# A relative-position bias table written to device memory once per query row, with keys in forward order

## The chip, the cores and the metric

The kernel runs on one core of one Trainium2 chip. A core has five engines that run side by side: TensorE (PE, matrix multiplies), VectorE (DVE), ScalarE (ACT), GpSimd (POOL) and SyncE (SP), which here only starts transfers. Transfers are carried by 16 DMA engines that all queues share. The metric is the device time of one execution in microseconds (us); lower is better.

## The reference, cut to what matters

A two-layer transformer over one sequence of 256 tokens with a model width of 2048, all in float32. Layer 0 mixes tokens by a local attention with 16 heads and by a gated linear recurrence, layer 1 by another attention; each layer ends in an MLP of width 8192. The change is in the attention of layer 0:

```python
def swa_sink_attention(q, k, v, sinks, rel_bias):      # q blocks of 128 queries, 256 keys each
    ...
    logits = jnp.einsum('bnqhgd,bnshd->bnhgqs', qb, kb, ...) * (HEAD_DIM_A ** -0.5)
    rel = (sj[None, :] - HIST) - qi[:, None]            # key minus query position, -255 .. 127
    bias = rel_bias[t5_bucket(rel)]                     # 32 buckets x 16 heads, looked up by distance
    ...
    logits = jnp.where(valid, logits + bias, -jnp.inf)  # window of whole 64-token chunks
    m = jnp.maximum(jnp.max(logits, axis=-1, keepdims=True), sink)
    p = jnp.exp(logits - m)
    w = p / (jnp.sum(p, axis=-1, keepdims=True) + jnp.exp(sink - m))
    out = jnp.einsum('bnhgqs,bnshd->bnqhgd', w, vb)
```

For one head the bias of query q and key k depends on k - q alone, so a 128 x 256 tile of it is one vector of 384 numbers, seen from a start that moves by one from row to row.

## The kernel before

**The bulk of the work.** Every projection is cut into "quads" of 512 output columns; a quad is eight places, a place is one weight block of 512 rows by 256 columns (512 KB). For each place SP starts one load (`load_quad`, L338) into one of four `raw` slots, ACT makes the high part (`split_hi`, L348), DVE the low part (`split_lo`, L355), and PE runs 16 matmuls (`pe_sub`, L376). ACT and DVE work three places ahead of PE (`AHEAD = 3`), and the load of a place is started as soon as the place four before it has been split, so a load is started seven places before PE uses it.

**Keys.** Other stages are hung into this stream by a number, the key: eight per quad, one per place. A stage with key 12 runs in each engine's program behind place 4 of quad 1. The order in each engine's queue is thus written out by hand, and an engine that waits in a hung-in stage holds back its part of the weight stream. `SWA_FIRST = (12, 22, 33, 45)` gives the first key of each of the four head groups g of the local attention (4 heads in each); for g = 0: query-key products on PE at key 12 (`swa_qk_pe`, L837, L840), the bias added by DVE at key 13 (`swa_bias_dve`, L856) and the row maximum behind it (`swa_max_dve`), exponentials on ACT from key 15 (`swa_exp_act`, L882), the division on POOL (`swa_norm_pool`, L898), transposes on PE at key 20 (`swa_tr_pe`).

**The start.** SP loads `x` and the first weights alternately (`start_sync`); ACT loads small parameters and the 32 x 16 bias table; PE transposes the norm weights, the bias table (L687) and then `x` (`x_pe_pair`, L678); DVE copies the results out (`start_dve`, L746 for the bias table). POOL (`start_pool`) then spreads the 32 buckets of the 16 heads to `rel_vec`, 16 partitions x 384 (L610, 31 copies), writes it to device memory (`rel_dram`, 16 x 384, L612), adds up squares for the first norm (L618, L620), clears `k_pad` (L625) and `gate_w` (L628) and loads the gate weights (L633). The gate weights are first used by PE at L978.

**The bias tiles.** `bias_pool` (L656) reads, for each head group, 128 rows x 4 heads x 256 numbers back from `rel_dram` into `bias`, where row p starts one number behind row p - 1. `rel_vec` holds the distances from +127 down to -256 and the keys lie in reverse order in `kv_t` (L1091). POOL waits for the read, masks two corners (L661, L662) and signals `bias_ready`, for which DVE waits in `swa_bias_dve`. Groups 0 and 1 are fetched one behind the other before POOL's first share of the attention, groups 2 and 3 later.

Of the kernel before, what the change touches and what calls it, by code (L numbers as in the profile page):

```python
# [36 lines left out]
P = 128  # L37
# [58 lines left out]
def build(nc, x, rel_bias, norm_mix, even_w_in, even_conv_w, even_conv_b, even_gate_a_w, even_gate_a_b,  # L96
# [7 lines left out]
    NB, HA = rel_bias.shape  # L104
# [22 lines left out]
    with ctx:  # L127
# [30 lines left out]
        sinks = sb("sinks", [P, HA])  # L158
# [26 lines left out]
        rel_rows, start_at = carve(start_at, [P])  # L185
# [25 lines left out]
        rel_dram = nc.dram_tensor("rel_dram", [HA, REL], F32, kind="Internal").ap()  # L211
# [31 lines left out]
        rel_zero, rel_t = sem("rel_zero"), sem("rel_t")  # L243
# [333 lines left out]
        def start_sync(sp):  # L577
# [8 lines left out]
            sp.dma_start(sinks[:], even_sinks[0].partition_broadcast(P)).then_inc(sink_in, 16)  # L586

        def start_act_loads(act):
            act.dma_start(prow[32:64, 0], norm_mlp.rearrange("l (t p) -> (l t) p", p=P)).then_inc(norm_in, 16)
            act.dma_start(prow[64:80, 0], final_norm.rearrange("(t p) -> t p", p=P)).then_inc(norm_in, 16)  # L590
            act.wait_ge(rel_zero, 1)
            act.dma_start(rel_rows[0:NB, 0:HA], rel_bias).then_inc(rel_in, 16)

        def start_pool(pool):
# [13 lines left out]
            pool.wait_ge(rel_t, 1)  # L608
# [3 lines left out]
            pool.dma_start(rel_dram, rel_vec[0:HA]).then_inc(rel_out, 16)  # L612
# [13 lines left out]

            pool.wait_ge(kpad_zero, 2)
# [7 lines left out]
        RANGES = bucket_ranges(range(P - 1, P - 1 - REL, -1))  # L635
# [11 lines left out]
        def bias_pool(pool, g):  # L647

            if g < 2:
                pool.wait_ge(x_pe, KT // 2)  # L650
            else:
                pool.wait_ge(swa_lg, 3 * (g - 1))
            pool.wait_ge(rel_out, 16)

            src = bass.AP(rel_dram.tensor, rel_dram.offset + 4 * g * REL, [[1, P], [REL, 4], [1, 2 * P]])
            pool.dma_start(bias[:, g % 2], src).then_inc(bias_in[g % 2], 16)  # L656
            pool.wait_ge(bias_in[g % 2], 16 * (g // 2 + 1))
            if g >= 2:
                pool.wait_ge(swa_p, 3 * (g - 1))

            pool.memset(bias[0:64, g % 2, :, 0:64], NEG).then_inc(bias_ready, 1)  # L661
            pool.memset(bias[64:128, g % 2, :, 192:256], NEG).then_inc(bias_ready, 1)  # L662
# [19 lines left out]
        def start_pe(pe):  # L682
# [3 lines left out]
            pe.wait_ge(rel_in, 16)  # L686
            nc.tensor.transpose(psum[:, 1, 0:NB], rel_rows[0:NB], ident[0:NB, 0:NB]).then_inc(par_pe, 1)  # L687
# [53 lines left out]
        def start_dve(dve):  # L741
            dve.memset(rel_rows[0:NB], 0.0).then_inc(rel_zero, 1)
            dve.wait_ge(par_pe, 1)
            dve.tensor_copy(pcol[:, 0, 0:80], psum[:, 0, 0:80]).then_inc(par_done, 1)
            dve.wait_ge(par_pe, 2)
            dve.tensor_copy(relT[0:HA], psum[0:HA, 1, 0:NB]).then_inc(rel_t, 1)  # L746
# [18 lines left out]
        def lru_par_dve(dve):  # L765
            dve.wait_ge(par_pe, 3)
# [59 lines left out]
        def swa_qk_pe(pe, g):  # L826
# [9 lines left out]
            for c in range(4):  # L836
                nc.tensor.matmul(psum[:, 4, c * P:(c + 1) * P], q_t[:, g % 2, c // 2, 0:P], k_pad[:, g, c % 2, P:2 * P],  # L837
                                 start=True, stop=True)
# [10 lines left out]
        def swa_bias_dve(dve, g):  # L849
# [5 lines left out]
            for n, src in enumerate((b[:, :, 0:P], b[:, 0:2, :], b[:, 2:4, :])):  # L855
                dve.tensor_tensor(part(lg[:, n], n), part(psum[:, 4 + n], n), src, ALU.add).then_inc(swa_lg, 1)  # L856

        def swa_max_dve(dve, g):
# [7 lines left out]
            if g == 0:  # L866
                dve.wait_ge(sink_in, 16)
            sink = sinks[:, 4 * g:4 * g + 4].unsqueeze(1).to_broadcast([P, 2, 4])

            def rows(n):  # L870
                return smx[:, n].rearrange("p (b c) -> p b c", b=2)

            link("dve", dve, dve.tensor_tensor(rows(1), rows(0), sink, ALU.max))
            link("dve", dve, dve.tensor_scalar(smx[:, 2], smx[:, 1], -1.0, None, ALU.mult))
            dve.tensor_tensor(rows(3), rows(2), sink, ALU.add).then_inc(swa_soft, 1)
# [44 lines left out]
        def swa_av_pe(pe, g):  # L920
            pe.wait_ge(swa_pt, 3 * (g + 1))
            nc.tensor.matmul(psum[:, 6], vdup[:, 1, g], prob_t[:, 0], start=True, stop=True)
# [161 lines left out]
        def even_in_leave(Q):  # L1084
            q = Q - Q_EVEN_IN

            def leave(which, eng, g):
                scale = 1.0
                if q == 0:
                    def dst(i):  # L1090
                        return kv_t[:, i, ::-1]  # L1091
# [353 lines left out]
```

## Time and profile before

| what | value |
|---|---|
| device time, median of 3 runs | 2168.29 us (2167.20 to 2168.43) |
| the profiled execution's own time | 2168.43 us |
| its span in the profile | 2166.6 us |
| PE busy | 2142.5 us (99%) |
| DVE, ACT, POOL busy | 1327.2 us (61%), 1139.7 us (53%), 53.7 us (2%) |
| moved by DMA | 389.68 MB, 180 GB/s on average |

The span runs from the first recorded instruction to the last; the time around it is 1.8 us. The profile names instructions by the line of the kernel that issues them ("L376"), by engine, and by what they write and read. A queue, such as SPq or ACTq, is the side of an engine that issues transfers. "PEclk" is the granted clock of TensorE, 1.00 being the upper of its levels.

### The profile page before, as it was taken

To read this page: it belongs to the slowest core of one execution; us is meant where nothing else is said; L and a number is where in the kernel's file an instruction comes from. 1 tells how busy PE (TensorE), PEld (TensorE's weight loads), DVE (VectorE), ACT (ScalarE), POOL (GpSimd) and SP (SyncE) were. 2 spreads that over 40 slices of the span, in tenths; PEclk is the share of its full clock that TensorE was granted. 3 is DMA by queue.
4 is the path that set the end of the run, shared out by engine and by line. 5 is a ranking of instruction groups with operands and counts; after the bars stand their busy time and mean duration, and the time that the engine had idled before them with its cause. 6 is when DMAs were issued, how large, how long until landed. Compare 5 with 4: busy or idle time off the path is not lost.

```text
span 2166.6 us, 34807 instructions
## 1 busy us (share of the span) xinstructions
PE 2142.5 (99%) x12171; PEld 1859.6 (86%) x12171; DVE 1327.2 (61%) x1875; ACT 1139.7 (53%) x1761; POOL 53.7 (2%) x88
## 2 busy tenths in 40 slices
PE   7999999999999999999999999999999999999998
PEld 6888888888888888888888888888888888888887
DVE  7687776556655655666555554766556556655654
ACT  6578555445544544555444555555445445544554
POOL 5121000000000000000000000000000000000000
PEclk9999999999999999999999999999999999999999
DMA  7454655655656566565655544555666665666553
GB/s 238 147 161 137 197 181 184 194 184 183 188 184 190 182 187 184 184 192 182 189 185 185 179 133 127 182 182 181 193 185 185 188 188 175 193 186 186 180 185 126
DMA packets 387645, 389.68 MB, mean 180 GB/s; under 512 B 12240, under 2 KB 385136, under 8 KB 387568
## 3 DMA queue, kind: packets, MB, share of 16 engines
q1 hardware_dynamic: 386640, 385.98, 57.6%
q0 software_dynamic: 800, 2.65, 0.4%
q8 instruction: 48, 0.79, 0.2%
q14 instruction: 29, 0.24, 0.0%
q10 hardware_dynamic: 128, 0.03, 0.0%
HBM read 386.48 MB, written 2.12 MB: 179 GB/s over the span
## 4 chain that ended last, share of the span: by engine, by line
PE 97%; DVE 1%; ACT 1%; POOL 1%; issue 0%; DMA 0%; ACTq 0%; DVEq 0%; POOLq 0%
PE psum L376 89%; PE psum L403 4%; PE psum L1128 0%; POOL relu_sq L898 0%; PE psum L1154 0%; PE psum L840 0%; PE psum L1170 0%; DVE w_split L355 0%; PE psum L978 0%; DMA mix<-in_rel_bias_dram 0%; PE psum L837 0%; PE psum L1156 0%; PE psum L1172 0%; PE psum L1155 0%; PE psum L1129 0%
## 5 line engine op out<-in xcount | busy, mean ns | idle before, releaser
L355 DVE TENSOR_TENSOR w_split<-raw,w_split 128x1024 fp32r<-128x1024 f32 x728 | 884.8, 1227 | 653.3 <-ACT w_split L348 648.9
L348 ACT ACTIVATE w_split<-raw 128x1024 fp32r<-128x1024 f32 x728 | 762.4, 1056 | 723.9 <-PE psum L376 678.4
L376 PE MATMUL psum<-hg_op,w_split 128*128 128x512 f32 (+1 forms) x6016 | 1074.3, 340 | 1.9 <-DVE hg_op L720 1.9
L376 PEld LDWEIGHTS psum<-hg_op,w_split 128*128 128x128 f32 x6016 | 924.3, 189 | 141.5 <-issue 4.0
L376 PE MATMUL psum<-ff_op,w_split 128*128 128x512 f32 (+1 forms) x5120 | 907.2, 340 | 0.0
L376 PEld LDWEIGHTS psum<-ff_op,w_split 128*128 128x128 f32 x5120 | 785.2, 188 | 117.7
L414 ACT ACTIVATE cross<-psum 128x256 f32<-128x256 f32 x348 | 122.2, 377 | 124.9 <-PE psum L376 124.6
L419 DVE TENSOR_TENSOR total<-psum,cross 128x256 f32<-128x256 f32 x348 | 138.0, 418 | 59.0 <-ACT cross L414 58.9
L480 ACT ACTIVATE relu_sq<-relu_sq 128x256 f32<-128x256 f32 x128 | 52.5, 410 | 82.7 <-DVE relu_sq L487 82.7
L403 PE MATMUL psum<-w_split,hg_op 128*128 128x512 f32 (+1 forms) x512 | 90.7, 340 | 0.0
L403 PEld LDWEIGHTS psum<-w_split,hg_op 128*128 128x128 f32 x512 | 78.5, 188 | 11.8
L490 DVE TENSOR_TENSOR ff_op<-relu_sq,ff_op 128x256 f32 (+1 forms) x128 | 54.5, 426 | 55.5 <-ACT ff_op L481 53.7
L465 DVE TENSOR_TENSOR h<-h,total 128x256 f32 (+1 forms) x160 | 59.9, 416 | 0.0
L481 ACT ACTIVATE ff_op<-relu_sq 128x256 f32 (+1 forms) x128 | 51.4, 402 | 0.0
L487 DVE SCALAR_TENSOR_TENSOR relu_sq<-total,rstd 128x256 f32<-128x256 f32 x128 | 47.9, 416 | 0.0
L424 ACT ACTIVATE relu_sq<-h 128x256 f32<-128x256 f32 (+1 forms) x48 | 19.7, 410 | 31.7 <-DVE h L465 31.7
L434 DVE TENSOR_TENSOR ssq<-ssq,relu_sq 128x256 f32<-128x256 f32 x48 | 20.2, 422 | 14.7 <-ACT hg_op L425 14.7
L425 ACT ACTIVATE hg_op<-h,pcol 128x256 fp32r<-128x256 f32 (+1 forms) x48 | 23.7, 495 | 0.0
L502 DVE SCALAR_TENSOR_TENSOR mix<-total,rstd 128x256 f32<-128x256 f32 x60 | 23.7, 436 | 0.0
L435 DVE SCALAR_TENSOR_TENSOR hg_op<-h,pcol,hg_op 128x256 fp32r<-128x256 f32 (+1 forms) x48 | 23.0, 478 | 0.0
L1146 DVE SCALAR_TENSOR_TENSOR mix<-psum,mix 128x384 f32<-128x384 f32 x16 | 8.9, 557 | 14.4 <-ACT mix L1141 14.4
L898 POOL TENSOR_TENSOR relu_sq<-relu_sq,smx 128x512 f32<-128x512 f32 x12 | 15.5, 1314 | 52.8 <-DVE smx L890 52.8
(154 smaller groups left out, 516.7 us busy)
## 6 DMA issues: line engine op xcount, KB each, us to landing
raw<-in_w_up_dram SPq DMA_DIRECT2D x256, 512.0 KB, 3.9
raw<-in_w_down_dram SPq DMA_DIRECT2D x256, 512.0 KB, 3.6
raw<-in_odd_w_in_dram SPq DMA_DIRECT2D x96, 512.0 KB, 3.5
raw<-in_even_w_in_dram SPq DMA_DIRECT2D x56, 512.0 KB, 4.4
raw<-in_even_w_out_dram SPq DMA_DIRECT2D x32, 512.0 KB, 4.6
raw<-in_odd_w_out_dram SPq DMA_DIRECT2D x32, 512.0 KB, 3.6
mix<-in_x_dram SPq DMA_DIRECT2D x4, 512.0 KB, 7.7
mix<-rel_dram POOLq DMA_DIRECT2D x4, 512.0 KB, 6.3
```

Of the source, the lines that this page charges most:

```text
L348: act.activation(w_hi[:, slot], raw[:, rs], ACT.Copy).then_inc(hi_done, 1)
L355: dve.tensor_tensor(w_lo[:, slot], raw[:, rs], w_hi[:, slot].bitcast(F32), ALU.subtract).then_inc(lo_done, 1)
L376: ins = nc.tensor.matmul(o, l, r, start=(k == 0 and n == 0), stop=(k == KT - 1 and n == 1), skip_group_check=True)
L403: ins = nc.tensor.matmul(o, l, r, start=(k == 0 and n == 0), stop=(k == KT - 1 and n == 1), skip_group_check=True)
L414: act.activation(cross[:, i], psum[:, i, S:2 * S], ACT.Copy).then_inc(cross_done, 1)
L419: dve.tensor_tensor(total[:, i], psum[:, i, 0:S], cross[:, i], ALU.add).then_inc(bank_free, 1)
L425: act.activation(tile(hg_op, n, 0, S), tile(h, n, 0, S), ACT.Copy, scale=pcol[:, 0, one(col + n)]).then_inc(prep_done, 1)
L465: eng.tensor_tensor(dst, dst, total[:, i], ALU.add).then_inc(h_ready, 1)
L480: eng.activation(sq[:, i], relu[:, i], ACT.Square).then_inc(sq_done, 1)
L481: eng.activation(tile(ff_op, n0 + i, 0, S), relu[:, i], ACT.Square).then_inc(sq_done, 1)
L487: eng.scalar_tensor_tensor(relu[:, i], total[:, i], 0.0, rstd, ALU.max, ALU.mult).then_inc(relu_done, 1)
L490: eng.tensor_tensor(tile(ff_op, n0 + i, S, 2 * S), sq[:, i], tile(ff_op, n0 + i, 0, S).bitcast(F32), ALU.subtract).then_inc(ff_ready, 1)
```

## The change

It changes how the bias tiles are made, and drops the reversal of the keys.

- `rel_dram` becomes 16 x 128 x 384: each of the 16 vectors of 384 numbers is written 128 times. POOL starts four such writes, one for every four heads, behind the clearing of `k_pad`, in the place of the one write ahead of the sums of squares. `bias_pool` waits for all four. Row p of a tile is then read from copy p, with a step of 383 numbers from row to row.
- The distances run upward from -255, the keys are kept in forward order, and the masks and the key and value halves change places accordingly.
- The bias table is loaded with heads on partitions by the transfer itself (512 numbers of 4 bytes, each by itself) instead of being transposed by PE and copied by DVE.
- `sinks` is laid out with a copy per query block, loaded by two transfers of 128 x 16 numbers in rows of four, so that three small DVE operations read it without a broadcast.

```diff
--- before.py
+++ after.py
@@ -101,7 +101,7 @@
     CHUNKS = DFF // D
-    NB, HA = rel_bias.shape
+    HA = rel_bias.shape[1]
     LW = even_conv_w.shape[2]
@@ -155,7 +155,7 @@
         lam = sb("lam", [P, 4, NL])
-        sinks = sb("sinks", [P, HA])
+        sinks = sb("sinks", [P, HA // 4, 2, 4])
         mix = sb("mix", [P, MIX])
@@ -182,7 +182,6 @@
         prow, start_at = carve(start_at, [2, P])
-        rel_rows, start_at = carve(start_at, [P])
         hs, at = carve(at, [NL, S])
@@ -208,7 +207,7 @@
 
-        rel_dram = nc.dram_tensor("rel_dram", [HA, REL], F32, kind="Internal").ap()
+        rel_dram = nc.dram_tensor("rel_dram", [HA, P, REL], F32, kind="Internal").ap()
 
@@ -240,7 +239,6 @@
         rel_in = sem("rel_in")
-        rel_zero, rel_t = sem("rel_zero"), sem("rel_t")
         rel_out = sem("rel_out")
@@ -583,13 +581,15 @@
                 sp.dma_start(prow[at_row:at_row + NL, 1], v[0].rearrange("(t p) -> t p", p=P)).then_inc(lru_in, 16)
-            sp.dma_start(sinks[:], even_sinks[0].partition_broadcast(P)).then_inc(sink_in, 16)
+            sk = even_sinks[0].rearrange("(g c) -> g c", c=4)
+            for tb in range(2):
+                sp.dma_start(sinks[:, :, tb, :], sk.partition_broadcast(P)).then_inc(sink_in, 16)
 
...
             act.dma_start(prow[64:80, 0], final_norm.rearrange("(t p) -> t p", p=P)).then_inc(norm_in, 16)
-            act.wait_ge(rel_zero, 1)
-            act.dma_start(rel_rows[0:NB, 0:HA], rel_bias).then_inc(rel_in, 16)
+            with nc.allow_non_contiguous_dma(reason="the small bias table, head on partition"):
+                act.dma_start(relT[0:HA], rel_bias.rearrange("b h -> h b")).then_inc(rel_in, 16)
 
@@ -605,11 +605,10 @@
 
-            pool.wait_ge(rel_t, 1)
+            pool.wait_ge(rel_in, 16)
             for b, r0, r1 in RANGES:
...
             pool.wait_ge(pool_seq, 2 + len(RANGES))
-            pool.dma_start(rel_dram, rel_vec[0:HA]).then_inc(rel_out, 16)
 
@@ -624,6 +623,9 @@
 
+            for g in range(HA // 4):
+                pool.dma_start(rel_dram[4 * g:4 * g + 4],
+                               rel_vec[4 * g:4 * g + 4].unsqueeze(1).to_broadcast([4, P, REL])).then_inc(rel_out, 16)
             pool.wait_ge(kpad_zero, 2)
@@ -632,7 +634,7 @@
         CONSTS = 4
-        RANGES = bucket_ranges(range(P - 1, P - 1 - REL, -1))
+        RANGES = bucket_ranges(range(-255, REL - 255))
 
@@ -650,16 +652,16 @@
                 pool.wait_ge(swa_lg, 3 * (g - 1))
-            pool.wait_ge(rel_out, 16)
-
-            src = bass.AP(rel_dram.tensor, rel_dram.offset + 4 * g * REL, [[1, P], [REL, 4], [1, 2 * P]])
+            pool.wait_ge(rel_out, 16 * HA // 4)
+
+            src = bass.AP(rel_dram.tensor, rel_dram.offset + 4 * g * P * REL + P - 1, [[REL - 1, P], [P * REL, 4], [1, 2 * P]])
             pool.dma_start(bias[:, g % 2], src).then_inc(bias_in[g % 2], 16)
...
 
-            pool.memset(bias[0:64, g % 2, :, 0:64], NEG).then_inc(bias_ready, 1)
-            pool.memset(bias[64:128, g % 2, :, 192:256], NEG).then_inc(bias_ready, 1)
+            pool.memset(bias[0:64, g % 2, :, 192:256], NEG).then_inc(bias_ready, 1)
+            pool.memset(bias[64:128, g % 2, :, 0:64], NEG).then_inc(bias_ready, 1)
 
@@ -683,8 +685,6 @@
             nc.tensor.transpose(psum[:, 0, 0:80], prow[0:80, 0], ident[0:80, 0:80]).then_inc(par_pe, 1)
-            pe.wait_ge(rel_in, 16)
-            nc.tensor.transpose(psum[:, 1, 0:NB], rel_rows[0:NB], ident[0:NB, 0:NB]).then_inc(par_pe, 1)
             for m in range(4):
@@ -739,11 +739,8 @@
         def start_dve(dve):
-            dve.memset(rel_rows[0:NB], 0.0).then_inc(rel_zero, 1)
             dve.wait_ge(par_pe, 1)
             dve.tensor_copy(pcol[:, 0, 0:80], psum[:, 0, 0:80]).then_inc(par_done, 1)
-            dve.wait_ge(par_pe, 2)
-            dve.tensor_copy(relT[0:HA], psum[0:HA, 1, 0:NB]).then_inc(rel_t, 1)
             x_dve_copy(dve, 0)
@@ -763,7 +760,7 @@
         def lru_par_dve(dve):
-            dve.wait_ge(par_pe, 3)
+            dve.wait_ge(par_pe, 2)
             dve.tensor_copy(pcol[:, 1, 0:8 * NL], psum[:, 5, 0:8 * NL]).then_inc(par_done, 1)
@@ -834,7 +831,7 @@
             for c in range(4):
-                nc.tensor.matmul(psum[:, 4, c * P:(c + 1) * P], q_t[:, g % 2, c // 2, 0:P], k_pad[:, g, c % 2, P:2 * P],
+                nc.tensor.matmul(psum[:, 4, c * P:(c + 1) * P], q_t[:, g % 2, c // 2, 0:P], k_pad[:, g, c % 2, 0:P],
                                  start=True, stop=True)
@@ -852,7 +849,7 @@
             b = bias[:, g % 2]
-            for n, src in enumerate((b[:, :, 0:P], b[:, 0:2, :], b[:, 2:4, :])):
+            for n, src in enumerate((b[:, :, P:2 * P], b[:, 0:2, :], b[:, 2:4, :])):
                 dve.tensor_tensor(part(lg[:, n], n), part(psum[:, 4 + n], n), src, ALU.add).then_inc(swa_lg, 1)
@@ -864,15 +861,11 @@
             if g == 0:
-                dve.wait_ge(sink_in, 16)
-            sink = sinks[:, 4 * g:4 * g + 4].unsqueeze(1).to_broadcast([P, 2, 4])
-
-            def rows(n):
-                return smx[:, n].rearrange("p (b c) -> p b c", b=2)
-
-            link("dve", dve, dve.tensor_tensor(rows(1), rows(0), sink, ALU.max))
+                dve.wait_ge(sink_in, 32)
+            sink = sinks[:, g].rearrange("p b c -> p (b c)")
+            link("dve", dve, dve.tensor_tensor(smx[:, 1], smx[:, 0], sink, ALU.max))
             link("dve", dve, dve.tensor_scalar(smx[:, 2], smx[:, 1], -1.0, None, ALU.mult))
-            dve.tensor_tensor(rows(3), rows(2), sink, ALU.add).then_inc(swa_soft, 1)
+            dve.tensor_tensor(smx[:, 3], smx[:, 2], sink, ALU.add).then_inc(swa_soft, 1)
 
@@ -919,7 +912,7 @@
             pe.wait_ge(swa_pt, 3 * (g + 1))
-            nc.tensor.matmul(psum[:, 6], vdup[:, 1, g], prob_t[:, 0], start=True, stop=True)
+            nc.tensor.matmul(psum[:, 6], vdup[:, 0, g], prob_t[:, 0], start=True, stop=True)
             nc.tensor.matmul(psum[:, 7], vdup[:, 0, g], prob_t[:, 1], start=True, stop=False)
@@ -1088,7 +1081,7 @@
                     def dst(i):
-                        return kv_t[:, i, ::-1]
+                        return kv_t[:, i]
                 elif q <= 2:
```

## Rows read from the trace of the kernel before

**Rows 1.** The page: busy time, and two DMA queues (packets, MB, share of 16 engines).
```profile
PE 2142.5 (99%) x12171; PEld 1859.6 (86%) x12171; DVE 1327.2 (61%) x1875; ACT 1139.7 (53%) x1761; POOL 53.7 (2%) x88
...
q1 hardware_dynamic: 386640, 385.98, 57.6%
q0 software_dynamic: 800, 2.65, 0.4%
```

**Rows 2.** Waits of PE: us in total, times, longest us.
```profile
PE psum L685 <- DMA mix<-in_final_norm_dram: 5.6, 1, 5.6
...
PE psum L837 <- DVE mix L502: 1.0, 1, 1.0
PE psum L687 <- DMA mix<-in_rel_bias_dram: 0.8, 1, 0.8
```

**Rows 3.** Timeline of the start: start us, duration us, what, idle before.
```profile
1.75 0.46 ACTq L592 DMA_DIRECT2D mix<-in_rel_bias_dram  x1
...
6.74 0.31 PE L687 MATMUL psum<-ident,mix 32*128 32x32 f32 x1 [0.78 <-DMA mix<-in_rel_bias_dram]
...
6.98 1.97 PE L678 MATMUL psum<-ident,mix 128*128 128x128 f32 x8
...
7.33 6.16 POOL L610 COPY mix<-mix 16x37 f32<-16x37 f32 x31 [4.92 <-DVE mix L746]
...
13.80 0.69 POOL L612 DMA_DIRECT2D rel_dram<-mix  x1 [0.30 <-POOL mix L610]
```

**Rows 4.** The first load of x alone (L581, issued at 1.27).
```profile
DMA to landing us min/median/max: 5.2/5.2/5.2
```

**Rows 5.** Timeline of POOL, 14 to 48 us.
```profile
14.51 4.16 POOL L618 TENSOR_TENSOR relu_sq<-relu_sq 128x512 f32<-128x512 f32 x3
20.58 1.52 POOL L618 TENSOR_TENSOR relu_sq<-relu_sq 128x512 f32<-128x512 f32 x1 [1.92 <-ACT relu_sq L705]
...
33.77 1.95 POOL L625 MEMSET mix<- 64x1024 f32 x2
...
40.63 0.78 POOL L656 DMA_DIRECT2D mix<-rel_dram  x1
...
47.33 0.31 POOL L662 MEMSET mix<- 64x256 f32 x1
```

**Rows 6.** The page's DMA issues: xcount, KB each, median us to landing.
```profile
mix<-rel_dram POOLq DMA_DIRECT2D x4, 512.0 KB, 6.3
...
rel_dram<-mix POOLq DMA_DIRECT2D x1, 24.0 KB, 4.0
...
sinks<-in_even_sinks_dram SPq DMA_DIRECT2D x1, 8.0 KB, 5.9
```

**Rows 7.** Timeline of DVE and ACT around the first bias addition.
```profile
61.73 1.89 DVE L856 TENSOR_TENSOR relu_sq<-psum,mix 128x512 f32<-128x512 f32 x3 [0.82 <-PE psum L840]
...
65.92 1.22 DVE L355 TENSOR_TENSOR w_split<-raw,w_split 128x1024 fp32r<-128x1024 f32 x1
...
70.34 0.39 ACT L882 ACTIVATE relu_sq<-relu_sq,smx 128x128 f32<-128x128 f32 x1
...
71.88 1.05 ACT L348 ACTIVATE w_split<-raw 128x1024 fp32r<-128x1024 f32 x1
```

**Rows 8.** The chain that ended last, in order of time: start us, duration us, what.
```profile
13.06 4.75 PE psum L376 x16
...
61.69 22.44 PE psum L376 x128
...
85.45 2.78 PE psum L376 x16
```

**Rows 9.** Stretches: us, busy of PE, PEld, DVE, ACT, POOL; PEclk, DMA share, GB/s.
```profile
6.00:13.00 7.00, 4.18 (x17) 3.31 (x17) 4.70 (x10) 4.00 (x7) 5.67 (x29) 1.00 1.07 392
```

**Rows 10.** The weight load (L338) issued at 48.6 us, beside the second bias read.
```profile
DMA to landing us min/median/max: 6.5/6.5/6.5
```

**Rows 11.** The stores of the four reversed key and value tiles (L502, 38 to 48 us).
```profile
L502 DVE SCALAR_TENSOR_TENSOR mix<-total,rstd x4: 415/416/418, 41.3 to 44.4; 128x256 f32<-128x256 f32 x4
```

## The prediction

> **What bounds the kernel.** I began with the busy times. PE is busy for 2142.5 of 2166.6 us [rows 1], so only 24 us lie open in which anything could be won, and a loss must come from PE waiting. The waits of PE say where those 24 us are: the first transpose waits 5.6 us for parameters, others a microsecond or so, and the change touches only the 0.8 us wait for the bias table [rows 2]. Next I read the timeline of the start and of POOL [rows 3 to 5], because the change lives there, and then the place where its product is consumed, DVE's first bias addition [rows 7]. The chain gives the pace: from 61.69 us on, 128 matmuls take 22.44 us, so a place of 16 matmuls takes 2.8 us [rows 8]. A place consumes 512 KB of weights, so the stream needs 524,288 B / 2.8 us = 187 GB/s, while the DMA engines together moved 392 GB/s when they were fullest [rows 9].
>
> **The start.** PE loses the wait of 0.78 us and a transpose of 0.31 us, and DVE a small copy [rows 3]. The next transposes need x, issued at 1.27 us and landed 5.2 us later [rows 4], at 6.47 us; before, they began at 6.98 us. The gain is 0.5 us, if the chain behind takes it over. Against it stands the bias table's new load, 512 numbers of 4 bytes instead of 32 rows. Nothing shows such a load. Only POOL waits for it. POOL now reaches the sums of squares without the write (0.69 us, and 0.3 us of wait), and before, it idled 1.92 us ahead of its fourth sum [rows 3, 5]. The copies take 6.16 us and the first three sums 4.16 us; with about 0.4 us between, they end 10.8 us after the landing, and the fourth starts at 20.58 us. So a landing by 9.8 us, 8 us after the issue at 1.75 us, is free. From below: a load of 512 pieces of 1 KB lands within 6.5 us when it shares the engines [rows 10]. From above: the 128 short rows of `sinks` took 5.9 us [rows 6], four times that is 23.6 us; it would land at 25.4, and POOL and the first norm behind it would be up to 15.6 us late. I take 0, because a count of 512 pieces is nearest to the 512 pieces of a weight load, and that bound lies inside what is free.
>
> **Edits that cost nothing.** The second `sinks` transfer occupies SP for one more issue of about 0.46 us, as that of the bias table did ACT [rows 3]; a weight load is started seven places ahead of its use, which covers it. Its landing is needed at 65 us. The four stores into reversed tiles took 416 ns each, 1.7 us in all [rows 11]; between 0 and that is saved on DVE, which there works ahead of PE, so nothing on the path. The matmuls, masks and the three small DVE operations keep their shapes and counts. The gate weights now land behind the writes, but PE uses them at key 32 at the earliest, 19 places of 2.8 us behind the 61.69 us of key 13 [rows 8], at 115 us. Should they land 45 us later than the write that I take, this cover would be gone too.
>
> **The write, which replaces one of 24 KB.** Four transfers of 4 x 128 x 384 x 4 B = 786 KB, 3.15 MB in all. POOL ends the clearing of `k_pad` at 33.77 + 1.95 = 35.7 us [rows 5]. An issue takes POOL 0.69 to 0.78 us [rows 3, 5], so the last one starts at 37.9 us; the four issues (3 us) delay only the `gate_w` clearing and loads. Behind them POOL waits for all four writes. Let W be the time from the last issue until all have landed, so they are through at T = 37.9 + W. Then comes the same read as before. It was issued at 40.63 us, and the second mask ended at 47.64 us: 7.0 us [rows 5]. The rows are still 1 KB each, so I keep the 7.0.
>
> The bias is ready at T + 7.0. DVE needs it at 61.73 us [rows 7]. Queued behind this wait on DVE are the maximum and the low part of the weights of place 1 of quad 2 (ends at 65.92 + 1.22 = 67.14 us). PE reaches that place four places after 61.69 us, at 72.9 us [rows 8]. So 5.8 us of lateness are covered, by weights that were already split. PE's stall is T + 7.0 - 61.7 - 5.8 = T - 60.5 us. ACT waits too, for the maximum: it started its exponentials at 70.34 us, 4.3 us behind DVE's end of it, and the high part behind them (71.88, for place 3 of quad 2) follows 1.5 us later [rows 7]. With the bias 13.2 us late (below) ACT starts at 66 + 13.2 = 79.2 us, its high part is done at 81.8 and DVE's low part at 83; PE, which resumes at 80.3, wants it two places later, at 85.9. So the stall is paid once.
>
> What is W? No row shows a transfer out of four partitions. Each of the four has a leading dimension of 4, so I give it four DMA engines, with 128 pieces of 1.5 KB (192 KB) for each, and the four transfers their own engines. The nearest rows are POOL's other transfers [rows 6]. The old write had one piece of 1.5 KB for each of 16 engines and took 4.0 us. A bias read has 32 pieces of 1 KB for each and took 6.3 us. From below: (6.3 - 4.0) / 31 = 0.074 us per KB, x 192 + 4.0 = 18.2 us. This is also what capacity gives, 3.15 MB / (392 - 187 GB/s) = 15.3 us, and 4.0. From above: 6.3 / 32 = 0.197 us per KB, x 192 = 37.8 us. I take 30 us, nearer to the upper end, because all engines draw from 16 partitions in one corner of the memory, which the reads that made the low end don't do, and the weights want half of every engine at the same time.
>
> The Trainium skill ("SBUF — State Buffer", section on door 1, the DMA port swizzle) says that four neighbouring partitions share one port and measured 27.6 GB/s on them. By that page, as an estimate, 786 KB takes 28.5 us, with all four in parallel, and the sum below would be 1.5 us less. No run here shows it yet.
>
> **The sum.** T = 37.9 + 30 = 67.9 us; stall 67.9 - 60.5 = 7.4 us. A stall may also cost speed behind it: PE's first 16 weight matmuls after the waiting at the start took 4.75 us, against 2.78 us later [rows 8], at a granted clock of 1.00 in that stretch too. After the wait of 1.0 us at L837 [rows 2] nothing was lost. 7.4 us is nearer to the start's 5.6 us, so I add 2.0 (bounds 0 and 2.0). Span: 2166.6 - 0.5 + 7.4 + 2.0 = 2175.5 us. The profiled execution has 1.8 us around its span (2168.43) and lies 0.1 over the median, so I say 2177.2 us. With both low ends (W = 18.2, T = 56.1, no stall) it would be 2167.8; with W = 37.8, 2185; with the 15.6 us at the start on top, 2200.
>
> **Rivals.**
> 1. *The write is hidden.* With W below 22.6 us T stays under 60.5 us and nothing is left but the 0.5 us of the start: 2167.8 us. For it: capacity is there, as the lower bound shows. Against it: it needs the engines nearly full for 20 us, from 16 partitions.
> 2. *All four transfers on the same four engines.* Then each has 786 KB: 786 KB / 24.5 GB/s (392 / 16) = 32 us alone, and at half that rate beside the weights 64 us. T is then up to 102 us, the stall 41.6, the time 2211 us; and if an engine draws slowly from its partition, four times 30 us gives T = 158 and 2267 us. For it: the leading dimension is 4 each time. Against it: successive transfers may take successive engines, which no row shows. The Trainium skill ("DMA: Bandwidth & Descriptors", rules for kernel authors) says that an outermost dimension below 16 confines a transfer to at most that many engines. No run here shows it so far.
> 3. *The weights starve.* Packets of POOL's queue are 2.65 MB / 800 = 3.3 KB, those of SP's 1.0 KB [rows 1]. If an engine alternates between the queues by packets, weights get 1.0 / 4.3 of 392 = 91 GB/s. A load is started seven places (19.6 us) ahead of use and lands in about 6.5 us [rows 10], so 13 us are covered. Over W = 30 us, 96 GB/s are missing, 2.9 MB or 5.5 places: 15.4 us, 2.4 us more than the cover, and under the 7.4 us of stall above, which contains it. It decides only if weights come at less than 65 GB/s; with none at all PE would lose 17 us (2187 us).
> 4. *Faster.* By more than 0.2% would need over 4.3 us of the 24 open ones; the change touches 1.3 us. It would need the whole start to be paced by the bias table, but x lands at 6.47 us.
>
> **Chances.** 0.2% of this time is 4.3 us, about what a measurement here can tell from no change. The bias late by a stall that costs more than that (my forecast): 0.52. Hidden, or a stall smaller than that: 0.28. Rival 2: 0.12. Rival 3: 0.06. Faster: 0.02. So slower has 0.70. The forecast's own range is 2172.6 to 2187. The range with 8 in 10 starts at the hidden case, 2167, and goes to 2200, into the first half of rival 2; above it lie about 0.1, below it 0.02, and little else is left out at either side.
>
> **What would show each step.** After the change the page must show about 5.8 MB on POOL's queue. The bias read of group 0 (L656) starts near 68 us instead of 40.6, and the chain holds it or its masks. DVE waits some 13 us before the first bias addition, then PE for DVE's low part of the weights, about 7 us, at one place near 70 to 80 us; after that the traces run at a constant distance. PE's first transposes of x start near 6.5 us. Weight loads between 40 and 68 us take well over 6.5 us to land. If L656 starts before 60 us, W was wrong and rival 1 holds; if PE waits several times between 40 and 70 us for ACT's high parts, rival 3; if L656 starts beyond 80 us, rival 2. I am wrong altogether if POOL reaches its fourth sum late.

## The result, and the profile after

The changed kernel takes 2204.95 us (median of 4 runs, 2204.65 to 2206.67) against 2168.28 us (2167.20 to 2168.43): 36.7 us or 1.7% slower, ratio 1.0170, 95% interval 1.0158 to 1.0182. The prediction was 2177.2 us with a range to 2200. The sign was right, the size was not: it lies 4.95 us above the range.

The page of the kernel after: busy time, and the two DMA queues of [rows 1].

```profile
PE 2147.9 (97%) x12170; PEld 1864.1 (85%) x12170; DVE 1328.2 (60%) x1873; ACT 1139.4 (52%) x1761; POOL 59.3 (3%) x91
...
q1 hardware_dynamic: 387552, 385.99, 56.7%
q0 software_dynamic: 3584, 5.79, 2.0%
```

POOL's queue moved 3.1 MB more, as worked out, yet over the whole span that is 2% of the engines' time. Such a share says nothing about a stretch of 45 us. The waits of PE of the kernel after (compare [rows 2]; L374 is the old L376, L834 the old L837, L837 the old L840):

```profile
PE psum L374 <- DVE w_split L353: 18.1, 2, 17.0
PE psum L834 <- DVE mix L500: 13.2, 1, 13.2
PE psum L687 <- DMA mix<-in_final_norm_dram: 5.2, 1, 5.2
PE psum L760 <- DVE h L713: 4.9, 1, 4.9
```

The first two are new and make 30 us. Both name DVE, but DVE waited for ACT and ACT for weights, as the timeline of these engines shows ahead of the longer wait:

```profile
74.21 1.06 ACT L346 ACTIVATE w_split<-raw 128x1024 fp32r<-128x1024 f32 x1 [24.98 <-DMA raw<-in_even_w_in_dram]
75.30 1.23 DVE L353 TENSOR_TENSOR w_split<-raw,w_split 128x1024 fp32r<-128x1024 f32 x1 [24.76 <-ACT w_split L346]
```

The chain of the kernel after, in order of time, shows it (compare [rows 8]):

```profile
12.59 13.86 DMA raw<-in_even_w_in_dram
...
39.42 5.68 PE psum L374 x32
...
47.80 40.82 DMA raw<-in_even_w_in_dram
...
94.25 2.07 PE psum L834 x8
96.32 3.41 PE psum L837 x8
99.73 22.66 PE psum L374 x128
```

Two weight loads stand in it. The one issued at 12.59 us took 13.9 us, the one issued at 47.80 us took 40.8; before, 3.4 to 6.5 us was usual. PE's steady matmuls behind the first norm begin at 39.42 us (before: 34.74), 4.7 us late; the 128 matmuls behind the first query-key products begin at 99.73 us (before: 61.69, [rows 8]), 38.0 us late. From there the distance stays within 0.5 us, up to the 37.7 us by which the span is longer. So there are two losses: 4.7 us at the start and 33.4 us between 39 and 100 us.

POOL's timeline of the kernel after (compare [rows 5]) has the write:

```profile
37.08 1.95 POOL L624 MEMSET mix<- 64x1024 f32 x2
38.98 4.55 POOL L627 DMA_DIRECT2D rel_dram<-mix  x4
...
87.06 0.78 POOL L658 DMA_DIRECT2D mix<-rel_dram  x1 [38.68 <-DMA rel_dram<-mix]
93.17 0.30 POOL L663 MEMSET mix<- 64x256 f32 x1 [5.32 <-DMA mix<-rel_dram]
93.53 0.31 POOL L664 MEMSET mix<- 64x256 f32 x1
```

An issue takes 1.1 us, not 0.7. The last begins at 42.4 us and all is through at T = 87.1 us, so W was 44.6 us. Now the DMA queues in the stretch 48 to 76 us of the kernel after (packets, MB, share of 16 engines):

```profile
q0 software_dynamic: 800, 2.66, 93.1%
q1 hardware_dynamic: 587, 0.59, 6.1%
```

All 16 engines are taken, 93% of their time by POOL's queue. That is 0.931 x 28 x 16 = 417 us of engine time for 2.66 MB, or 241 ns for a piece of 1.5 KB (the gate loads in the same queue are counted in). A weight piece of 1 KB costs 0.061 x 448 us / 587 = 47 ns. And the weights got 0.59 MB in 28 us, 21 GB/s of the 187 they need. In these 28 us each engine took 50 packets of POOL's queue and 37 of SP's. That is not far from one for one, as if the queues took turns by packets, 0.52 us for one of 3.3 KB, 0.05 us for the other; the turns themselves are not seen.

The rest of the 33.4 us is speed. Of the two waits 29.2 us are new (the old L837 waited 1.0). The stretches 65 to 70 and 94 to 100 us of the kernel after (columns as in [rows 9]) and PE's matmuls behind the first wait, from its timeline:

```profile
65.00:70.00 5.00, 0.00 (x0) 0.00 (x0) 0.00 (x0) 0.00 (x0) 0.00 (x0) 0.50 1.02 123
94.00:100.00 6.00, 5.75 (x18) 5.04 (x19) 1.65 (x3) 1.10 (x2) 1.15 (x3) 0.50 0.85 272
```
```profile
76.58 4.44 PE L374 MATMUL psum<-hg_op,w_split 128*128 128x512 f32 x16 [17.04 <-DVE w_split L353]
94.25 2.07 PE L834 MATMUL psum<-mix 128*128 128x128 f32 x8 [13.23 <-DVE mix L500]
```

The granted clock fell to 0.50, the lower level of 1.2 GHz, while PE was idle, and behind each wait PE ran slowly: 16 matmuls in 4.44 us instead of 2.78, the matmuls of L834 in 2.07 instead of 1.16, those of L837 in 3.41 instead of 1.73. Together 4.3 us; 29.2 + 4.3 = 33.5.

### The profile page after: what moved, and what is told of

It is laid out like the page before. It is cut to its first block, busy times and chain, and to the rows that moved or that the text cites. A ratio compares the mean times of both kernels' runs of the same rounds, so it can differ in the third digit from the quotient of the medians.

```text
span 2204.3 us, 34808 instructions
## 1 busy us (share of the span) xinstructions
PE 2147.9 (97%) x12170; PEld 1864.1 (85%) x12170; DVE 1328.2 (60%) x1873; ACT 1139.4 (52%) x1761; POOL 59.3 (3%) x91
## 4 chain that ended last, share of the span: by engine, by line
PE 95%; DMA 2%; ACT 1%; SPq 1%; DVE 0%; POOL 0%; issue 0%; ACTq 0%; DVEq 0%; POOLq 0%
PE psum L374 87%; PE psum L401 4%; DMA raw<-in_even_w_in_dram 2%; PE psum L837 0%; PE psum L1121 0%; POOL relu_sq L891 0%; PE psum L1147 0%; PE psum L1163 0%; PE psum L971 0%; PE psum L834 0%; SPq L579 0%; PE psum L1149 0%; DVE w_split L353 0%; PE psum L1165 0%; PE psum L1148 0%
## 5 line engine op out<-in xcount | busy, mean ns | idle before, releaser
L374 PE MATMUL psum<-hg_op,w_split 128*128 128x512 f32 (+1 forms) x6016 | 1078.0, 341 | 18.4 <-DVE w_split L353 18.1
L374 PEld LDWEIGHTS psum<-hg_op,w_split 128*128 128x128 f32 x6016 | 927.4, 189 | 158.8 <-DVE w_split L353 18.9
L374 PE MATMUL psum<-ff_op,w_split 128*128 128x512 f32 (+1 forms) x5120 | 907.1, 340 | 0.0
L374 PEld LDWEIGHTS psum<-ff_op,w_split 128*128 128x128 f32 x5120 | 785.1, 188 | 117.6
L422 ACT ACTIVATE relu_sq<-h 128x256 f32<-128x256 f32 (+1 forms) x48 | 19.7, 410 | 31.9 <-DVE h L463 31.9
L834 PE MATMUL psum<-mix 128*128 128x128 f32 x32 | 5.3, 319 | 13.3 <-DVE mix L500 13.2
## 6 DMA issues: line engine op xcount, KB each, us to landing
rel_dram<-mix POOLq DMA_DIRECT2D x4, 768.0 KB, 37.7
```

The source lines that it names most:

```text
L374: ins = nc.tensor.matmul(o, l, r, start=(k == 0 and n == 0), stop=(k == KT - 1 and n == 1), skip_group_check=True)
```

## The experiments

Ratios are to the kernel before, run on the same chip beside each group. "Piece" is a run of 1.5 KB of the write; its price is engine time by share, as above. The diffs are cut; "..." stands for what is left out.

**e1: sinks loaded once**, the rest as after.

```diff
...
-            sk = even_sinks[0].rearrange("(g c) -> g c", c=4)
-            for tb in range(2):
-                sp.dma_start(sinks[:, :, tb, :], sk.partition_broadcast(P)).then_inc(sink_in, 16)
+            sp.dma_start(sinks[:], even_sinks[0].partition_broadcast(P)).then_inc(sink_in, 16)
...
```

> The kernel after with sinks loaded once (128 rows of 16 numbers) and read with a broadcast, as before. In the kernel after the two sinks transfers carry 1024 pieces of 16 B on SP's queue just ahead of a weight load that was issued at 12.59 us and took 13.9 us to land, where the same load took 5.4 us before; PE's first norm matmul ends 4.7 us later than before although the first weight matmul came 0.9 us earlier. Theory A (the small sinks pieces hold up SP's queue): that load lands in 5 to 6 us again, the first norm is back at about 34 us or earlier, and the time falls by 4.7 to 5.6 us, to 2199.3 to 2200.3. Theory B (the bias table's 512 pieces of 4 B, or the longer copies on POOL, make the start late): the load still takes about 14 us or POOL ends late, and the time stays within 1 us of 2205.

2200.74 us (ratio 1.0149, 1.0132 to 1.0166), 4.2 us less than after, a little short of the expected 4.7. The weight load at the same place:

```profile
DMA to landing us min/median/max: 6.3/6.3/6.3
```

It had been 13.9 us. Theory A holds: it is the 1024 pieces of 16 B ahead of it in its own queue. Not all of the start comes back, though: in the chain of e1 PE's steady matmuls begin at 36.07 us, not at 34.74 as before. The 1.3 us that are left fit the bias table's load, which costs 1.8 us alone (e6).

**e2: one write of 16 heads**, and **e3: the source on 128 partitions**, and **e5: 16 partitions eight apart.** All three change only the write. e3 and e5 draw from `h`, another tensor with other numbers, and wait until it is ready; e2 waits for its one write.

```diff
 e2
...
+            pool.dma_start(rel_dram, rel_vec[0:HA].unsqueeze(1).to_broadcast([HA, P, REL])).then_inc(rel_out, 16)
...
 e3
+            pool.wait_ge(h_ready, KT)
...
+                pool.dma_start(rel_dram[4 * g:4 * g + 4].rearrange("h p r -> p h r"),
+                               h[:, 0:6].rearrange("p a s -> p (a s)").rearrange("p (h r) -> p h r", h=4)).then_inc(rel_out, 16)
 e5
+            pool.wait_ge(h_ready, KT)
...
+                src = h[32 * g:32 * g + 32:8, 0:2].rearrange("p a s -> p (a s)")[:, 0:REL]
+                pool.dma_start(rel_dram[4 * g:4 * g + 4], src.unsqueeze(1).to_broadcast([4, P, REL])).then_inc(rel_out, 16)
```

> The kernel after with the four writes of four heads replaced by one write of 16 heads, same bytes, same 1.5 KB pieces, same 16 source partitions; the leading dimension is 16 and not 4. Theory C (a leading dimension of 4 confines each transfer to four engines and that is what makes the write slow): with 16 engines from the start the write is through in 15 to 20 us, the weight loads land in under 12 us, and the time falls by 20 us or more, to 2185 or less. Theory P (the source is the limit: 16 partitions that feed the engines at about 230 ns for each piece of 1.5 KB): the write still needs 35 to 46 us from its issue, POOL's part of the DMA time stays near 30 us per engine, and the time stays between 2198 and 2208; issuing is 3 us shorter.

2198.63 us (1.0139, 1.0122 to 1.0156), 6.3 us less. From the timeline of POOL of e2:

```profile
38.52 1.22 POOL L626 DMA_DIRECT2D rel_dram<-mix  x1
...
74.92 0.79 POOL L656 DMA_DIRECT2D mix<-rel_dram  x1 [30.29 <-DMA rel_dram<-mix]
```

and its DMA queue, 44 to 74 us:

```profile
q0 software_dynamic: 713, 3.05, 93.2%
```

The write takes 36.4 us instead of 48.1 from the first issue, with one issue in place of four, and a piece costs 0.932 x 30 x 16 = 447 us for 3.05 MB, or 225 ns. So the form of the transfer has some part (the saving of 11.7 us is more than the 3.3 us of issues), but theory C, 20 us or more, falls.

> The kernel after with the four writes fed from h, 128 partitions with 4 x 384 numbers each, in place of rel_vec: same bytes, same 512 pieces of 1.5 KB per write, same destination, so only the source and with it the leading dimension (128) change; the bias values are then not the bias, so the output isn't the reference's. Theory P (source partitions are the limit): pieces take well under 120 ns, the writes are through within 20 us of the first issue, the weight loads land in under 12 us, PE's two waits of 17.0 and 13.2 us are gone, and the time is 2171 to 2176, that is the 4.7 us of the start plus up to 4. Theory D (the destination or the bytes are the limit: 3.15 MB written to device memory beside the weights): pieces still take 230 ns and the time stays at 2200 to 2207.

2178.64 us (1.0050, 1.0033 to 1.0067), 26.3 us less than after. POOL in e3, its queue from 38 to 60 us, and the weight load issued at 44.5 us:

```profile
54.32 0.77 POOL L659 DMA_DIRECT2D mix<-rel_dram  x1 [7.38 <-DMA rel_dram<-h]
```
```profile
q0 software_dynamic: 1028, 3.94, 53.3%
```
```profile
DMA to landing us min/median/max: 13.5/13.5/13.5
```

The same bytes in the same pieces to the same place are through in 15.4 us from the first issue; a piece costs 73 ns (0.533 x 22 x 16 = 188 us for 3.94 MB). Theory D falls. e3 changes the number of partitions, the repeats and the leading dimension together; e5 parts them. The loads took 12 to 14 us, not under 12, and PE still waited 4.5 us at the query-key products; the result is 2.6 us above the expectation.

> The kernel after with the four writes fed from 16 partitions of h that lie eight apart (0, 8, ... 120), 384 numbers each, every row written 128 times as in the kernel after: leading dimension 4, 16 source partitions, same bytes and pieces, but the partitions don't neighbour each other; the bias values are not the bias, so the output isn't the reference's. Theory P1 (neighbouring source partitions share a way out of the memory; four engines draw through one): pieces take about half of 233 ns or less, the weights get more than double their share, and the time falls by 15 to 35 us, to 2170 to 2190. Theory P2 (one partition read again and again is slow in itself) and theory C (four engines per transfer): nothing changes, 233 ns and 2203 to 2207.

2187.03 us (1.0088, 1.0071 to 1.0105), 17.9 us less. DMA queues of e5, 42 to 62 us:

```profile
q0 software_dynamic: 2072, 3.09, 78.3%
q1 hardware_dynamic: 1337, 1.33, 19.9%
```

0.783 x 20 x 16 = 251 us for 3.09 MB: 125 ns for a piece, half of 241. The number of partitions, the repeated rows and the leading dimension of 4 are as in the kernel after; the tensor is another, and the partitions are no neighbours. That is P1. It is half and not a quarter although no two partitions are neighbours any more. The Trainium skill ("SBUF — State Buffer", section on door 1) puts partitions 0 to 3 and 32 to 35 on one port, and the others in like pairs, which would leave two engines to a port here; the 125 ns agree (2 x 1536 B / 125 ns = 25 GB/s).

**e8: 8 source partitions instead of 16**, so that eight engines draw from four neighbours.

```diff
-                               rel_vec[4 * g:4 * g + 4].unsqueeze(1).to_broadcast([4, P, REL])).then_inc(rel_out, 16)
+                               rel_vec[4 * (g // 2):4 * (g // 2) + 4].unsqueeze(1).to_broadcast([4, P, REL])).then_inc(rel_out, 16)
```

> The kernel after with the four writes fed from 8 partitions in place of 16: writes 0 and 1 both from partitions 0 to 3, writes 2 and 3 from 4 to 7, so eight engines draw from each group of four neighbours; same bytes, pieces and destinations. The bias of half of the heads is then that of others, so the output isn't the reference's. Theory P1 (four neighbouring partitions have one way out, of some 26 GB/s in all): a piece of 1.5 KB takes about 460 ns instead of 233, the writes need 70 to 85 us instead of 48, and the time rises by 25 to 40 us, to 2230 to 2245. Theory P2 (the rate belongs to one partition or one engine): 233 ns for a piece, or up to 2215.

2233.34 us (1.0301, 1.0285 to 1.0316); the profiled execution took 2226.91. DMA queues of e8, 44 to 100 us:

```profile
q0 software_dynamic: 1227, 3.00, 95.5%
q1 hardware_dynamic: 539, 0.54, 2.7%
```

A piece costs 438 ns, nearly double. So the price follows the number of engines at one group of four neighbours: 241 ns for four, 438 for eight, that is 4 x 1536 B / 241 ns = 25 GB/s and 8 x 1536 B / 438 ns = 28 GB/s for a group.

**e9: the write on ACT's queue.**

```diff
-            for g in range(HA // 4):
-                pool.dma_start(rel_dram[4 * g:4 * g + 4],
...
+        def rel_write_act(act):
+            act.wait_ge(pool_seq, 2 + len(RANGES))
+            for g in range(HA // 4):
+                act.dma_start(rel_dram[4 * g:4 * g + 4],
+                              rel_vec[4 * g:4 * g + 4].unsqueeze(1).to_broadcast([4, P, REL])).then_inc(rel_out, 16)
+
+        at_key("act", 6, rel_write_act)
```

> The kernel after with the four writes started by ACT, on its hardware queue, at key 6 (about 43 us) and not by POOL; same bytes, pieces and source. Theory P1 (the source partitions hold the engines): the pieces still take about 230 ns, weight loads take 30 to 45 us to land, 2195 to 2210. Theory Q (POOL's queue, whose packets were larger than SP's before, takes the turns of the weights): on a hardware queue the weights keep their pace, loads land in under 12 us, and the time falls by 20 us or more. The issues themselves may hold ACT for 2 to 4 us.

2274.68 us (1.0489, 1.0472 to 1.0507). Neither theory foresaw this. ACT's timeline, the queue from 50 to 150 us, PE's waits, and the weight loads issued in the same stretch:

```profile
43.39 72.82 ACTq L1046 DMA_DIRECT2D rel_dram<-mix  x4
```
```profile
q10 hardware_dynamic: 1737, 2.65, 22.6%
```
```profile
PE psum L374 <- DVE w_split L353: 77.6, 3, 67.2
PE psum L831 <- DVE mix L500: 20.3, 1, 20.3
```
```profile
DMA to landing us min/median/max: 18.0/25.4/36.3
```

The share is 3.6 of 16 engines, and the writes took from 43.39 to 166.26 us, where POOL went on: all four went to the same four engines, one behind the other (the prediction's rival 2, on another queue). ACT was held 73 us by the issues, so it split no weights, and PE's wait of 67.2 us is that. The rest is again starved weights: ACT was free from 116 us on, but the loads issued at 119 to 150 us took 18 to 36 us to land, and PE waited 20.3 us more. (The last 9.6 us of waiting are the late bias: DVE waited 13.4 us for POOL's second mask, and its splits behind that came late.) So the weights do not keep their pace beside this write on a hardware queue either, and theory Q falls, as far as it takes POOL's queue for the cause. A piece cost 208 ns here as well (0.226 x 1600 us / 1737), so the price does not belong to POOL's queue.

**e4, e6, e7: the small edits on the kernel before.** e7 has the sinks alone (the reverse of e1's diff), e4 has it and the diff of e6:

```diff
 e6
...
-            act.wait_ge(rel_zero, 1)
-            act.dma_start(rel_rows[0:NB, 0:HA], rel_bias).then_inc(rel_in, 16)
+            with nc.allow_non_contiguous_dma(reason="the small bias table, head on partition"):
+                act.dma_start(relT[0:HA], rel_bias.rearrange("b h -> h b")).then_inc(rel_in, 16)
...
```

> The kernel before with the new layout and the two transfers of sinks and nothing else. If the 1024 pieces of 16 B on SP's queue cost the same here as undoing them saved in e1 (4.2 us): 2171.5 to 2173.5, with the next weight load landing after about 14 us. Rival: they cost it only together with the bias table's 512 pieces of 4 B in the same engines: then below 2170.

2171.71 us (1.0015, 1.0006 to 1.0024), 3.2 us over the kernel before; the next load took 14.0 us. As expected.

> The kernel before with the bias table loaded with heads on partitions and nothing else of the change (no transpose on PE, no copy on DVE). The first weight matmul came 0.9 us earlier in the kernel after (12.17 against 13.06 us). If the chain hands that on: 2167.2 to 2167.8, faster than before by 0.5 to 1 us. Rival: POOL starts its copies 1.6 us later and needs 1.5 us more for them, so the sums of squares are late and the first norm takes the gain back: 2168 to 2170.

2170.35 us (1.0008, 0.9999 to 1.0017): 1.8 us over the kernel before, at the edge of what is measured, and not faster. PE in e6:

```profile
10.02 1.97 PE L676 MATMUL psum<-ident,mix 128*128 128x128 f32 x8 [1.93 <-DMA mix<-in_x_dram]
12.20 2.21 PE L374 MATMUL psum<-hg_op,w_split 128*128 128x512 f32 x6 [0.21 <-DVE hg_op L716]
```

The first weight matmul came 0.9 us earlier (before: 13.06), although the second part of x landed 0.8 us later than before, and yet the norm's matmul ended at 36.3 instead of 34.4 us. DVE in the kernel before, then DVE, POOL and PE in e6:

```profile
18.95 0.87 DVE L720 SCALAR_TENSOR_TENSOR hg_op<-h,pcol,hg_op 128x256 fp32r<-128x256 f32 x2
19.74 3.44 DVE L355 TENSOR_TENSOR w_split<-raw,w_split 128x1024 fp32r<-128x1024 f32 x2
```
```profile
17.32 3.36 DVE L716 SCALAR_TENSOR_TENSOR hg_op<-h,pcol,hg_op 128x256 fp32r<-128x256 f32 x2
20.61 4.51 DVE L353 TENSOR_TENSOR w_split<-raw,w_split 128x1024 fp32r<-128x1024 f32 x2
17.65 6.38 POOL L616 TENSOR_TENSOR relu_sq<-relu_sq 128x512 f32<-128x512 f32 x4
22.94 7.42 PE L374 MATMUL psum<-hg_op,w_split 128*128 128x256 f32 x32 [2.20 <-DVE w_split L353]
```

DVE was 1.6 us ahead of the kernel before when it began these four operations (17.32 against 18.95 us) and 1.9 us behind at their end. POOL's copies ended 3.1 us later in e6, so its sums now run beside them. The kernel before shows the same price: the split that lay beside a sum of POOL took 2.31 us, the other 1.22. So POOL's lateness seems to cost the time, by way of DVE. This is read from the traces; no run moves the sums alone.

> The kernel before with the small edits of the change, but not the write: bias table loaded with heads on partitions, sinks in two transfers of 512 pieces each; one 24 KB write and reversed keys as before. If the write accounts for 32 to 34 us of the loss and the two sinks transfers for the rest, this one is at 2172 to 2173.5, 3.7 to 5 us over the kernel before, its weight load behind the sinks takes about 14 us to land and no load later more than 7 us. Rival: the forward order of keys or the masks cost something themselves; then it is below 2171 and e1 plus this one leave several us unexplained.

2172.17 us (1.0016, 1.0007 to 1.0025): 3.6 us over the kernel before; in its profile PE's steady matmuls begin at 39.31 us, as in the kernel after, so the small edits are the whole of the loss at the start. The write and the forward order that belongs to it cost the rest, 2204.95 - 2172.17 = 32.8 us. The forward order was not tried alone, but e3 has it too, and with its fast write it lies only 6.5 us above e4.

**e10 and e11: writes that nobody reads**, added to the kernel before behind its first two bias reads; e11 starts one instead of four (`range(1)`, and it waits for one).

```diff
...
+            for g in range(4):
+                pool.dma_start(rel_copies[4 * g:4 * g + 4],
+                               rel_vec[4 * g:4 * g + 4].unsqueeze(1).to_broadcast([4, P, REL])).then_inc(copies_out, 16)
             for g in range(4):
+                if g == 1:
+                    pool.wait_ge(copies_out, 16 * 4)
                 swa_norm_pool(pool, g)
```

> The kernel before, with its own 24 KB write and bias reads, plus the four writes of 786 KB to a tensor that nobody reads, started by POOL behind the bias reads of groups 0 and 1 (about 55 us); the first bias is ready at 47.6 us as before, so no late bias can cost anything. Theory R (the prediction's rival 3: the writes starve the weights): PE waits for DVE's split weights in one or two long waits between 60 and 105 us, weight loads take 30 us and more, and the time rises by 22 to 35 us, to 2190 to 2203. Theory F (the prediction's forecast: the loss is the late bias): within 3 us of the kernel before.

2191.91 us (1.0104, 1.0086 to 1.0122), 23.0 us more. The bias was ready as before; the waits of PE of e10, and its load issued at 57.2 us:

```profile
PE psum L378 <- DVE w_split L357: 16.8, 2, 16.4
PE psum L910 <- POOL relu_sq L900: 5.6, 3, 3.7
```
```profile
DMA to landing us min/median/max: 35.0/35.0/35.0
```

No late bias, and 23 us are lost: theory R. The wait at L910 stands behind the late splits as well: POOL began its share at 102.05 us, when DVE had got to its part, and its own wait for the writes comes after that share.

> As e10, but only one of the four unused writes, a quarter of the bytes. Theory E (what counts is how long any of the 16 engines is held: every weight load needs all of them, and the four engines of this write have the same 128 pieces of 233 ns): weight loads take 25 us and more again and the time rises by 15 to 32 us, to 2184 to 2200. Theory V (the bytes count: a quarter of the volume, well inside the 13 us by which the weights are loaded ahead): within 3 us of the kernel before, loads land within 12 us. If the rate of 26 GB/s belongs to the four partitions, and only four engines want it, the pieces keep their 233 ns.

2184.49 us (1.0070, 1.0052 to 1.0088), 15.6 us more, for 786 KB. The stretch 70 to 80 us of e11, PE's wait, POOL's queue from 62 to 90 us, and the load issued at 57.2 us:

```profile
70.00:80.00 10.00, 8.27 (x48) 6.94 (x46) 1.09 (x3) 1.77 (x9) 0.00 (x0) 1.00 0.26 33
```
```profile
PE psum L378 <- DVE w_split L357: 13.3, 1, 13.3
```
```profile
q0 software_dynamic: 147, 0.65, 21.7%
```
```profile
DMA to landing us min/median/max: 31.9/31.9/31.9
```

The share of 0.26 is that of four engines, so twelve are idle, and a weight load still takes 32 us; that fits a load of which a part stands in the queues of the other four. A quarter of the bytes costs two thirds of the time: theory E. A piece cost 230 ns (0.217 x 28 x 16 = 97 us for 0.65 MB) with one group of four neighbours in use, as with four groups at once, so the limit lies in the group and not in the traffic as a whole.

## Why the prediction was right or wrong

**What held.** PE is the bound and can only lose. The volume, the place of the write in POOL's program, its being spread over all 16 engines, and the read behind it (7.0 us taken, 93.84 - 87.06 = 6.8 measured) were right. So was the loss of speed behind a stall, though not its size: 2.0 taken for one wait, 4.3 us measured for two. PE's first transposes started at 6.10 us (6.5 expected).

**The step that failed** is rival 3, "the weights starve", with its 91 GB/s, its "2.4 us more than the cover" and its chance of 0.06, and with it the claim that the bias's stall contains that wait. It took the packet sizes and the turns from the right rows, but let both queues run at full engine speed. The forecast itself said that the write would be slow because of its source; an engine that takes 0.52 us over a packet of the write makes the weights wait for it, and they got 21 GB/s. The two steps were kept apart, though one causes the other. (The limit of 65 GB/s given there should be 60: 30 x (1 - 60 / 187) - 13 is the 7.4 us.) With the measured W of 44.6 us the rival's own sum gives 44.6 x (1 - 21 / 187) - 13 = 26.6 us of waiting, and 4.3 us of speed on top make 30.9 of the 33.4 us measured.

**The forecast's own mechanism**, the late bias, was there but did not decide. With the measured T its formula gives 87.1 - 60.5 = 26.6 us, the same as the rival's sum, and a time of 2196.4 us. That it comes near is luck: the bias was ready at 93.84 us, but DVE began the addition only when PE's products were done, as its timeline shows:

```profile
99.77 1.89 DVE L853 TENSOR_TENSOR relu_sq<-psum,mix 128x512 f32<-128x512 f32 x3 [3.41 <-PE psum L837]
```

The weights were later still, and both of PE's long waits lie ahead of this addition. e10 has the starved weights without the late bias.

**The terms of the sum**, in the profile: the start lost 4.7 us where 0.5 were to be gained, the stall was 29.2 us and not 7.4, the speed behind it cost 4.3 us and not 2.0. The stall is by far the largest miss, but without the 5.2 us of the start the time would have lain just inside the range.

**W** was 44.6 us, not 30. The source was named as the reason for leaning to the upper end, and e3, e5 and e8 bear it out. But 37.8 us was no upper end: 128 pieces x 241 ns are 30.8 us for the writes' share alone, and the turns of weights and the gate loads come on top. The section of the Trainium skill cited there ("SBUF — State Buffer", section on door 1) agrees with the trace: 27.6 GB/s on four neighbouring partitions, 25 to 28 here. Its 28.5 us were the engines' time, and the weights' turns were missing from them.

**Rival 1** (hidden) did not happen; even e3, with a fast source, lost time, 6.5 us over e4. That the leading dimension of 4 confines a transfer is seen in e11 and e9 (shares of 0.26 and 0.226, near 4 of 16). The Trainium skill ("DMA: Bandwidth & Descriptors", rules for kernel authors) states this rule, and the traces agree. POOL's four writes took different engines (share 0.931), so **rival 2** did not come about there. Its sign did: the bias read started beyond 80 us, at 87.06. The sign could not tell four engines in turn from sixteen slow ones.

**The small edits** were put at nothing and cost 3.6 us. The sinks were judged by SP's issue time and by when they are needed, not by the weight load behind them in the same queue: 3.2 to 4.2 us. The bias table's load landed after 7.1 us, inside the 8 us called free, and still e6 is 1.8 us slower and not 0.5 faster. The working took 6.16 us for POOL's copies, which measured 7.40 in e6 and 7.65 in the kernel after (why is open), and it looked at POOL's slack and not at DVE, whose operations take longer beside POOL's sums.

No variant tried beats the kernel before.

## What to carry to other kernels

Price a transfer beside a stream by the engine time of its slowest piece, not by its bytes: a load spread over all engines waits for the slowest of them, and a slow transfer on four engines delays it almost as much as one on sixteen (31.9 and 35.0 us to landing). Where a transfer repeats a few rows, look at which partitions they lie in, and spread them; that halved the loss here and did not remove it. And small pieces belong behind the loads that matter in their queue, not ahead of them.

## What the runs showed of the hardware

- Four neighbouring partitions gave 25 to 28 GB/s together, whether four or eight engines drew from them (241 and 438 ns for 1.5 KB), and on ACT's queue 4 x 1536 B / 208 ns = 30 GB/s. With the 16 source partitions eight apart a piece cost 125 ns, with 128 partitions 73 ns.
- 1024 pieces of 16 B (16 KB) ahead of a 512 KB load in one queue made it land after 13.9 us instead of 5.4.
- On ACT's queue four such transfers used the same four engines in turn and held ACT for 73 us in issuing; on POOL's queue they used all sixteen and held POOL for 4.6 us.
- The granted clock was 0.50 in 65 to 70 us, with PE idle since 59.5 us, and the first 16 matmuls behind the wait took 4.44 us instead of 2.78.
- A low-part split on DVE took 1.22 us alone and 2.3 us beside POOL's sums.
